# A hybrid attention layer: the first output weight unit is passed through the weight ring

## The edit

Output unit 0 is no longer loaded into `y_parts` behind gate unit 11. It becomes unit 16 of the ring, between the last gate unit and the first query: loaded into slot 0 of `raw`, split from there into its own tiles `wo[0]` and `wo[1]` at that place in the order of ScalarE and VectorE. Every query and key unit moves on by one slot; the split of a query or key that takes the slot of a gate unit waits for the gate unit one later than before, and the first key is split ahead of the wait for the constants. The broadcast of the decay rows is issued behind the high split of the first key unit and not behind that of the first query unit. Two unused tiles of 32 columns, one ahead of `w` and one behind it, are dropped.

```diff
--- before.py
+++ after.py
@@ -38,18 +38,18 @@
 V_UNITS = KT
 V_WIDTH = D_MODEL + HEADS
 V_PITCH = 1056
-RING_SHIFT = 32
 V_GROUPS = ((0, HALF), (HALF, HALF + SEQ), (HALF + SEQ, V_WIDTH))
 PIECES = (((0, SEQ), (SEQ, HALF), (HALF, HALF + SEQ), (HALF + SEQ, V_WIDTH)), ((0, HALF), (HALF, V_WIDTH)),
           ((0, HALF), (HALF, V_WIDTH)))
 PIECED = len(PIECES)
 PIECES_BEFORE = (0, 3, 4)
 G_UNITS, QK_UNITS = PAIRS, 2 * PAIRS
-UNITS = V_UNITS + G_UNITS + QK_UNITS
-QK_0 = V_UNITS + G_UNITS
+OUT_IN_RING = V_UNITS + G_UNITS
+QK_0 = OUT_IN_RING + 1
+UNITS = QK_0 + QK_UNITS
 RING = 4
 OUT_OWN = 4
-OUT_BEHIND = (V_UNITS + 3, V_UNITS + 5, V_UNITS + 11, V_UNITS + 13)
+OUT_BEHIND = (V_UNITS + 5, V_UNITS + 11, V_UNITS + 13)
 EPS = 1e-6
 SCALE = HEAD_DIM ** -0.5
 MASKED = -1e32
@@ -87,9 +87,7 @@
         wf = sb("wf", [P, KT, HEADS])
         row_ssq = sb("row_ssq", [P, HEADS])
         raw = sb("raw", [P, RING, V_PITCH])
-        sb("ring_shift", [P, RING_SHIFT])
         w = [sb(f"w_{n}", [P, RING, V_PITCH], F32R) for n in PARTS]
-        sb("ring_shift_back", [P, RING_SHIFT])
         wo = [sb(f"wo_{n}", [P, OUT_OWN, D_MODEL], F32R) for n in PARTS]
         v = sb("v", [P, TT, 2 * HEADS, 2, HEAD_DIM], F32R)
 
@@ -237,11 +235,13 @@
             def load_unit(r, s):
 
                 sp.wait_ge(s_lo, r * RING + s + 1 - RING)
-                sp.dma_start(raw[:, s, 0:UNIT], w_units[r * RING + s]).then_inc(s_raw_in[s], 16)
+                u = r * RING + s
+                src = w_out[0] if u == OUT_IN_RING else w_units[u if u < OUT_IN_RING else u - 1]
+                sp.dma_start(raw[:, s, 0:UNIT], src).then_inc(s_raw_in[s], 16)
 
             def load_out_unit(j):
-                if j > 1:
-                    sp.wait_ge(s_olo, j - 1)
+                if j == 3:
+                    sp.wait_ge(s_olo, 1)
                 sp.dma_start(raw_out[j % 2], w_out[j]).then_inc(s_raw_out_in[j % 2], 16)
 
             for u in range(RING, V_UNITS):
@@ -257,7 +257,7 @@
             for u in range(V_UNITS, QK_0 + 2 * RING):
                 load_unit(u // RING, u % RING)
                 if u in OUT_BEHIND:
-                    load_out_unit(OUT_BEHIND.index(u))
+                    load_out_unit(OUT_BEHIND.index(u) + 1)
 
 
             for i in range(1, PAIRS + 1):
@@ -267,7 +267,7 @@
                     elif u < UNITS + RING:
                         sp.wait_ge(s_lo, u + 1 - RING)
                         sp.dma_start(raw[:, u % RING, 0:UNIT], w_out[OUT_OWN + u - UNITS]).then_inc(s_raw_in[u % RING], 16)
-            sp.wait_ge(s_olo, OUT_OWN)
+            sp.wait_ge(s_olo, OUT_OWN - 1)
             sp.dma_start(gpost_row[:, :], g_post[0:1, :].to_broadcast((P, D_MODEL))).then_inc(s_gpost_in, 16)
             sp.wait_ge(s_h32, KT)
             sp.dma_start(x_nat, x).then_inc(s_xnat_in, 16)
@@ -388,7 +388,7 @@
                 nc.scalar.activation(w[0][:, s, 0:width], raw[:, s, 0:width], ACT.Copy).then_inc(s_hi, 1)
 
             def out_unit_high(j):
-                act.wait_ge(s_raw_out_in[j % 2], 16 * (j // 2 + 1))
+                act.wait_ge(s_raw_out_in[j % 2], 16 * ((j + 1) // 2))
                 nc.scalar.activation(wo[0][:, j, :], raw_out[j % 2], ACT.Copy).then_inc(s_ohi, 1)
 
 
@@ -450,7 +450,6 @@
             unit_high(3, 48, V_UNITS)
             value_high(1, 2)
             value_high(1, 1)
-            out_unit_high(0)
             act.wait_ge(s_fabs, 1)
             nc.scalar.activation(forget[:, 1, :, :], forget[:, 1, :, :], ACT.Exp, scale=-1.0).then_inc(s_fexp, 1)
             act.wait_ge(s_fexp, 1)
@@ -465,9 +464,8 @@
             act.wait_ge(s_decay, 1)
             act.dma_start(decay_dram, decay_row).then_inc(s_decay_st, 16)
             unit_high(3, 64, V_UNITS + 4)
-            unit_high(0, 80, V_UNITS + 5)
-            act.wait_ge(s_decay_st, 16)
-            act.dma_start(decay[:, :, :], decay_dram.partition_broadcast(P)).then_inc(s_decay_in, 16)
+            act.wait_ge(s_raw_in[0], 80)
+            nc.scalar.activation(wo[0][:, 0, :], raw[:, 0, 0:UNIT], ACT.Copy).then_inc(s_hi, 1)
             unit_high(1, 80, V_UNITS + 6)
 
             def probs_high(d):
@@ -506,12 +504,12 @@
 
             def query_high(i):
 
-                act.wait_ge(s_used, QK_0 + 1 + 2 * i)
+                act.wait_ge(s_used, QK_0 + 2 * i)
                 scale = 1.0 if i < FOX_PAIRS else q_scale[:, i - FOX_PAIRS:i - FOX_PAIRS + 1]
                 nc.scalar.activation(q[0][:, i % 4, :], bank[q_bank[i]][:, 0:SEQ], ACT.Copy, scale=scale).then_inc(s_qhi, 1)
 
             def key_high(i):
-                act.wait_ge(s_used, QK_0 + 2 + 2 * i)
+                act.wait_ge(s_used, QK_0 + 1 + 2 * i)
                 nc.scalar.activation(k[0][:, i % 2, :], bank[k_bank[i]][:, 0:SEQ], ACT.Copy).then_inc(s_khi, 1)
 
             def gates_silu():
@@ -520,7 +518,8 @@
 
             def next_high(u):
 
-                unit_high(u % RING, 16 * (u // RING + 1), u + 1 - RING)
+                used = u + 1 - RING if u - RING < OUT_IN_RING else u - RING
+                unit_high(u % RING, 16 * (u // RING + 1), used)
 
             def query_unit(i):
 
@@ -532,6 +531,9 @@
 
             act.wait_ge(s_const, N_CONST)
 
+            next_high(key_unit(0))
+            act.wait_ge(s_decay_st, 16)
+            act.dma_start(decay[:, :, :], decay_dram.partition_broadcast(P)).then_inc(s_decay_in, 16)
             next_high(query_unit(1))
             gates_silu()
             query_high(0)
@@ -557,7 +559,7 @@
             key_high(3)
             next_high(key_unit(5))
 
-            act.wait_ge(s_olo, OUT_OWN)
+            act.wait_ge(s_olo, OUT_OWN - 1)
             for d in range(1, QUADS - 1):
                 query_high(2 * d + 2)
                 probs_high(d - 1)
@@ -710,7 +712,7 @@
                                         ALU.subtract).then_inc(s_hlo, 1)
 
             def out_unit_low(j):
-                dve.wait_ge(s_ohi, j + 1)
+                dve.wait_ge(s_ohi, j)
                 nc.vector.tensor_tensor(wo[1][:, j, :], raw_out[j % 2], wo[0][:, j, :].bitcast(F32),
                                         ALU.subtract).then_inc(s_olo, 1)
 
@@ -744,16 +746,18 @@
             dve.wait_ge(s_ftr, 1)
             nc.vector.tensor_tensor_scan(decay_row, ones_row, f_ps[0:HEADS, 0:SEQ], 0.0,
                                          ALU.mult, ALU.add).then_inc(s_decay, 1)
-            out_unit_low(0)
             unit_low(2, 15)
             gate_product(V_UNITS + 4)
             normed_low(0)
             unit_low(3, 16)
             gate_product(V_UNITS + 5)
-            unit_low(0, 17)
+            dve.wait_ge(s_hi, OUT_IN_RING + 1)
+            nc.vector.tensor_tensor(wo[1][:, 0, :], raw[:, 0, 0:UNIT], wo[0][:, 0, :].bitcast(F32),
+                                    ALU.subtract).then_inc(s_lo, 1)
             gate_product(V_UNITS + 6)
             normed_low(1)
             unit_low(1, 18)
+            unit_low(2, 19)
             gate_product(V_UNITS + 7)
             out_unit_low(1)
 
@@ -1077,11 +1081,11 @@
 
             def query(i, halfway=None):
                 pe.wait_ge(s_lo, QK_0 + 1 + 2 * i)
-                column_unit(bank[q_bank[i]], 2 * (i % 2), h, halfway)
+                column_unit(bank[q_bank[i]], (QK_0 + 2 * i) % RING, h, halfway)
 
             def key(i):
                 pe.wait_ge(s_lo, QK_0 + 2 + 2 * i)
-                column_unit(bank[k_bank[i]], 2 * (i % 2) + 1, h)
+                column_unit(bank[k_bank[i]], (QK_0 + 1 + 2 * i) % RING, h)
 
             pe.wait_ge(s_hlo, 1)
             pe.wait_ge(s_gmul, G_UNITS - 1)
@@ -1138,7 +1142,7 @@
                 t, cols, dst = out_groups[g]
                 for p in pairs:
                     for a, b in PASSES:
-                        wide = wo[b][:, p, cols] if p < OUT_OWN else w[b][:, p - OUT_OWN, cols]
+                        wide = wo[b][:, p, cols] if p < OUT_OWN else w[b][:, (UNITS + p - OUT_OWN) % RING, cols]
                         last = nc.tensor.matmul(dst, y[a][:, p, t * P:(t + 1) * P], wide,
                                                 start=p == 0 and (a, b) == PASSES[0],
                                                 stop=p == PAIRS - 1 and (a, b) == PASSES[-1])
@@ -1148,7 +1152,7 @@
             transposes(2)
             scores(6)
             scores(7)
-            pe.wait_ge(s_olo, OUT_OWN)
+            pe.wait_ge(s_olo, OUT_OWN - 1)
             pe.wait_ge(s_ylo, 1)
             out_part(0, range(0, 2))
             pe.wait_ge(s_ylo, 2)
```

## The computation

```python
h = rms_norm(x, g_pre)                      # x: 256 x 1024, float32
proj = h @ w_in                             # q, k, v, gate of two groups of 8 heads x 64, and 8 forget columns
q_a, k_a, v_a, g_a, f_a, q_b, k_b, v_b, g_b = split(proj)
F = cumsum(log_sigmoid(f_a + bias))         # per head, over the sequence: the "decay rows"
# group A, causal: softmax(q_a.k_a / 8 + F[t] - F[s]) v_a
# group B: one block of 256, so causal attention with ALiBi: softmax(q_b.k_b / 8 - slope * (t - s)) v_b
y = concat(att_a * silu(g_a), att_b * silu(g_b))
out = x + rms_norm(y @ w_out, g_post)
```

## The kernel as it stood

| | |
|---|---|
| median of 3 runs | 144.2 us (143.92 to 144.43) |
| profiled execution | 143.9 us, span in the profile 142.1 us |
| TensorE busy | 134.8 us (95%) |
| VectorE busy | 109.1 us (77%) |
| ScalarE busy | 96.9 us (68%) |
| GpSimd busy | 38.9 us (27%) |
| DMA | 26.96 MB, mean 190 GB/s |

### Profiler output for the unedited kernel

The page is one execution under the profiler, slowest core; times in us unless marked ns, Lnnn a source line. Parts: engine busy times, 40 slices in busy tenths (PEclk is TensorE's granted clock), DMA queues, the critical chain, the costliest instruction groups (busy, mean ns, idle before and its releaser), DMA issues.

```text
span 142.1 us, 2849 instructions
## 1 busy us (share of the span) xinstructions
PE 134.8 (95%) x1074; PEld 127.6 (90%) x1074; DVE 109.1 (77%) x226; ACT 96.9 (68%) x199; POOL 38.9 (27%) x59
## 2 busy tenths in 40 slices
PE   7989999999999999999999999999999999999930
PEld 7879999999999999999999999999998888988830
DVE  0384967999999898988898995999679835561691
ACT  4377989379965478886883977788969913351860
POOL 3621100000000078000399417050565470320002
PEclk9999999999999999999999999999999999999995
DMA  3799999489765999855368704449800000000034
GB/s 107 218 346 383 405 395 350 133 344 325 243 191 173 393 406 311 318 160 178 127 214 250 261 12 152 148 148 253 342 5 0 0 0 0 5 0 0 0 148 148
DMA packets 9725, 26.96 MB, mean 190 GB/s; under 512 B 1384, under 2 KB 2416, under 8 KB 9456
## 3 DMA queue, kind: packets, MB, share of 16 engines
q1 hardware_dynamic: 9120, 25.57, 52.4%
q10 hardware_dynamic: 592, 1.22, 2.3%
HBM read 25.73 MB, written 1.06 MB: 189 GB/s over the span
## 4 chain that ended last, share of the span: by engine, by line
PE 87%; DMA 3%; DVE 3%; ACT 2%; SPq 1%; issue 1%; POOLq 1%; ACTq 0%
PE bank L950 47%; PE score_banks L960 11%; PE bank L1142 7%; PE score_banks L1142 5%; PE score_banks L1047 4%; PE value_banks L960 4%; DMA raw<-in_w_units 3%; PE value_banks L1058 1%; PE value_banks L1070 1%; PE value_banks L1074 1%; PE value_banks L1059 1%; DVE x_t L911 1%; ACT squares L603 1%; PE bank L1060 1%; DVE h L905 1%
## 5 line engine op out<-in xcount | busy, mean ns | idle before, releaser
L634 DVE TENSOR_TENSOR w_lo<-raw,w_hi 128x1024 fp32r<-128x1024 f32 (+1 forms) x33 | 44.4, 1349 | 5.6 <-ACT w_hi L388 5.5
L388 ACT ACTIVATE w_hi<-raw 128x1024 fp32r<-128x1024 f32 (+1 forms) x33 | 34.5, 1055 | 6.4 <-PE bank L950 3.2
L950 PE MATMUL bank<-h_hi,w_hi 128*128 128x256 f32 x128 | 35.8, 280 | 0.0
L950 PE MATMUL bank<-h_lo,w_hi 128*128 128x256 f32 x128 | 35.4, 276 | 0.0
L950 PE MATMUL bank<-h_hi,w_lo 128*128 128x256 f32 x128 | 35.4, 276 | 0.0
L950 PEld LDWEIGHTS bank<-h_hi,w_hi 128*128 128x128 f32 x128 | 24.0, 188 | 0.4
L950 PEld LDWEIGHTS bank<-h_lo,w_hi 128*128 128x128 f32 x128 | 24.0, 188 | 0.0
L950 PEld LDWEIGHTS bank<-h_hi,w_lo 128*128 128x128 f32 x128 | 24.0, 188 | 0.0
L344 POOL TENSOR_TENSOR probs<-probs,row_inv 128x256 f32<-128x256 f32 (+1 forms) x16 | 15.7, 1006 | 27.8 <-DVE row_inv L787 27.6
L950 PE MATMUL bank<-xg_hi,w_hi 128*128 128x256 f32 x64 | 17.9, 279 | 0.0
L950 PE MATMUL bank<-xg_lo,w_hi 128*128 128x256 f32 x64 | 17.8, 278 | 0.0
(11 more groups left out here) (173 smaller groups left out, 322.8 us busy)
## 6 DMA issues: line engine op xcount, KB each, us to landing
raw<-in_w_units SPq DMA_DIRECT2D x30, 512.0 KB, 4.9
raw<-in_w_out SPq DMA_DIRECT2D x4, 512.0 KB, 3.3
h<-in_x SPq DMA_DIRECT2D x2, 512.0 KB, 8.0
y_parts<-in_w_out SPq DMA_DIRECT2D x2, 512.0 KB, 5.9
gpost_row<-in_w_out SPq DMA_DIRECT2D x2, 512.0 KB, 5.6
squares<-decay_rows_scratch ACTq DMA_DIRECT2D x1, 1024.0 KB, 5.9
x_t<-in_x SPq DMA_DIRECT2D x1, 1024.0 KB, 7.4
raw<-in_w_units SPq DMA_DIRECT2D x3, 256.0 KB, 5.0
```

What stands on the lines that cost most here:

```text
L388: nc.scalar.activation(w[0][:, s, 0:width], raw[:, s, 0:width], ACT.Copy).then_inc(s_hi, 1)
L634: nc.vector.tensor_tensor(w[1][:, s, 0:width], raw[:, s, 0:width], w[0][:, s, 0:width].bitcast(F32), ALU.subtract).then_inc(s_lo, 1)
L950: last = nc.tensor.matmul(dst, stationary(a, j), moving(b, j), start=n == 1, stop=n == count * len(PASSES))
```

## A guess before measuring

TensorE was taken to bound the kernel from 29.3 to 51.9 us; the first query's lateness (0.3 us) and the first key's (0 to 0.3) summed to +0.3 us, giving 144.5 us, range 143.9 to 145.1.

## On the chip

Change in run time: +0.84%.

| | before | after |
|---|---|---|
| median | 143.92 us (143.66 to 144.43, 11 runs) | 145.23 us (144.31 to 145.99, 11 runs) |
| profiled execution | 143.9 us, span 142.1 | 145.23 us, span 143.4 |
| ratio to before | | 1.0084, 95% interval 1.0063 to 1.0105 |

The account below looks back on a forecast made before the run.

Parts of the forecast that it names:

- the same sum: Late first query, estimated at 0.3 us, plus 0 to 0.3 for the first key: +0.3 us, a little more if late.
- That TensorE bounds the kernel here, so that relief elsewhere can't shorten it: From 29.3 to 51.9 us TensorE is always busy; taking work from ScalarE, VectorE or DMA cannot by itself shorten the end.
- the rival that TensorE steps faster with one split less beside it: First stretch at the second's rate: -0.14 us, with more behind it 143.7 us; faster by over 0.3% had chance 0.10.
- The first query's split 0.15 us late, 0.3 us with wake-up and refill: First query's low part ends at 51.72 us, TensorE ready about 51.6; 0.3 us estimated with wake-up and array refill.
- The chain over the second query's split, the silu and query 0: Second query's split waits until about 51.7 us, silu ends near 56.0, query 0's high part 56.0, low part near 56.4.
- The broadcast, issued 5 us later, still lands and is masked before the first logits: Decay rows' broadcast and masks, ahead of the first logits: the later issue is in time; no cost added to the sum.
- the 0 to 0.3 us for the first key: First key's low part ends near 60.05 us, TensorE wants it at about 60.1; may cost 0 to 0.3 us.

## Looking back

### Why the prediction was wrong

It forecast 144.5 us (143.9 to 145.1), a loss of 0.3 us on the 144.2 us of three runs; on the 143.92 us of eleven runs the same sum gives 144.2. Measured were 145.23 us against 143.92, ratio 1.0084, so the loss is about four times as large.

**The main cause of the outcome.** TensorE stalls 0.9 us ahead of the second key unit, for the low part of the first key, and 0.4 us ahead of the first query. Passing output unit 0 through the ring puts the second query into the slot of the last gate unit; its split runs at 51.77 and not 49.11, ahead of the activation table's load and the silu, so the high part of query 0 comes at 55.97 and not 54.47. From there the chain runs over two VectorE splits that GpSimd's masks of the decay rows now stretch from 1.22 us each to 1.57 and 1.76. The first key's low part ends at 60.91, where TensorE wanted it near 60.2. The stretch is 0.9 of the 1.3 us by which TensorE is late; the other 0.4 is what the shifted ring leaves without it (an estimate: with both splits at 1.22 us the second key would have started near 60.05 us, where TensorE without its first stall would have wanted it near 59.8, and the slower second step adds 0.1). With the first key's parts put ahead of output unit 2, and the first query's split ahead of a part of h, both stalls vanished and the ratio fell to 1.0029 (1.0008 to 1.005). With the shifted ring taken out and the late broadcast kept it was 0.9989 (0.9956 to 1.0022); there the masks began at 57.85 us, too late to meet the splits ahead of the first key's low part.

**That TensorE bounds the kernel here, so that relief elsewhere can't shorten it: right in the main, and the rival that TensorE steps faster with one split less beside it came true at twice its price.** The stretch from 29.3 to 40.5 us has one split less on ScalarE (10.03 us busy and not 10.92). The rival put that at 0.14 us; the first four gate units took 10.89 us in place of 11.21, so 0.32. In the profiled execution they began 0.37 us later (29.49 and 29.12 us), which hides it: the fifth gate unit began at 40.77 and 40.71 us. What makes the units faster is not shown. ScalarE's split, the load that went with it (DMA share 0.67 and not 0.81) and the two dropped tiles all changed, and no run parts them.

**The first query's split 0.15 us late, 0.3 us with wake-up and refill: right in mechanism, 0.4 us in the trace.** As a term that adds to a sum it was wrong. With that split moved ahead of a part of h, so that this stall was gone, the stall ahead of the second key was longer by 0.6 us and the span no shorter (143.5 and 143.4 us); the timed ratio, 1.0061 (1.0035 to 1.0086), does not settle it alone. The second key's start hangs on a chain through ScalarE and VectorE that this stall does not touch.

**The chain over the second query's split, the silu and query 0: right, and well placed.** Silu done near 56.0 was forecast and 56.07 measured; query 0's high part was put at 56.0 and began at 55.97.

**The step that failed: "The broadcast, issued 5 us later, still lands and is masked before the first logits", and with it the 0 to 0.3 us for the first key.** The broadcast was priced only by who reads it, and its masks were put at nothing. They read SBUF on GpSimd while VectorE's splits read two tensors there, and the two slow each other. The trace of the kernel before had it: with the masks from 50.63 to 56.40 us, the low split at 53.33 took 1.77 us, and the one at 57.41, with GpSimd idle, 1.21. Moved to 56.36 to 61.16 us, the masks fall on the two splits ahead of the first key's low part. The prediction put the end of that part at 60.05; it ended at 60.91. With the masks held back until it was through, and everything else of the change kept, the splits took 1.23 and 1.22 us and the ratio was 1.0043 (1.001 to 1.0077). Held back they stretch the next splits: in that kernel's profiled execution the 0.55 us won at the second key were lost again ahead of the second group of logits. The Trainium skill, SBUF — State Buffer, section "Who interferes with whom", says that a VectorE instruction with two SBUF inputs contends with a GpSimd instruction that reads SBUF. The traces agree: 1.22 us alone and up to 1.78 beside a mask for the split, 0.74 us alone and up to 1.75 beside a split for the mask.

**What it did not look at: when the units land.** Each query and key is loaded one place later in the ring, against the same TensorE. With the broadcast at its old place in the changed kernel the second query's unit landed only at 52.97 us, and the two comparable runs took 145.74 and 146.09 us. So by these two runs the cost of the late broadcast through its masks is the lesser of two. The spread of the changed kernel stays open: five of its eleven runs took 144.31 to 144.69 us and five 145.62 to 145.99, and the profiled one, at 145.23, lies between. Landing times may be a part: in two of the experiments' traces with the late broadcast the second query's split waited for its load, to 52.12 and 52.52 us; in the changed kernel's own it did not. But 7 of 24 later runs of the kernel before took 144.73 to 145.47 us too, with the other 17 at 143.74 to 144.26, so not all of it need come from the change.

### What to carry to other kernels

One more unit in a ring moves every unit behind it nearer to its use, twice: its slot is freed one user later, and its load starts one place later. Check each, and not the first alone, down the chain of what stands behind it on the same engine, here a table load, a silu and the parts of the next operands. When work is moved in time, ask not only whether its reader still has it in time, but beside whom it now runs: a GpSimd operation that had been over moved on to the two VectorE splits that had no slack left. Moving that operation once more is no cure by itself, as it falls on the next splits. And stalls on one path don't add: take one away and look whether the next one grows by as much.

### What was not expected of the hardware

- A 512 KB unit issued 1.3 us behind the 1 MB broadcast was 7.41 us on its way, where the median of its kind between 40 and 62 us was 5.4 us in that trace and 4.8 in the trace of the change. The broadcast itself took from 5.9 us (the kernel before) to 8.8 us (with the masks held back); the change's took 7.1.
- A GpSimd mask of 128 x 256 takes 0.74 us with no split beside it and up to 1.75 beside one. So more than half of a mask's busy time can be waiting for VectorE. The one of the two that began first kept its own time: a mask from 57.06 us took 0.75 and the split from 57.31 took 1.57; before the change a split from 50.50 us took 1.22 and the mask from 50.63 took 1.69.
- After its two new stalls TensorE's second matmul starts 0.20 and 0.23 us behind the first and not 0.11, so each costs about 0.1 us more than the gap ahead of the first.
